# First block: differential heads' queries in 128-row tiles with zero rows for the other map

**Profiler page.** How to read it: one execution, slowest core, us unless ns; L and a number is a source line. 1 busy time by engine, 2 the same in 40 slices (tenths; PEclk the granted TensorE clock), 3 DMA queues, 4 the chain that set the end, 5 groups by cost and what they waited for, 6 DMA issues and landing times.

```text
span 1309.0 us, 18060 instructions
## 1 busy us (share of the span) xinstructions
PE 1186.9 (91%) x7582; PEld 892.0 (68%) x7582; DVE 467.3 (36%) x940; ACT 395.5 (30%) x762; POOL 28.7 (2%) x44
## 2 busy tenths in 40 slices
PE   6999999999999999999999889777779998997865
PEld 5999999777577999999886645332248685443221
DVE  4665544350443565655554201000025613110001
ACT  4533344122353443343255311000123623110001
POOL 0000000100010000000200000000002000000000
PEclk9999999899858999999999999988879998998897
DMA  9644443632101555554384569999985725999996
GB/s 369 251 167 172 183 157 134 214 132 97 65 1 56 202 194 185 176 187 179 112 321 162 193 276 422 423 423 423 423 333 222 308 93 225 423 423 423 423 423 267
DMA packets 45335, 322.69 MB, mean 247 GB/s; under 512 B 5192, under 2 KB 5448, under 8 KB 7104
## 3 DMA queue, kind: packets, MB, share of 16 engines
q1 hardware_dynamic: 43872, 314.71, 60.7%
q0 software_dynamic: 688, 3.69, 0.9%
q10 hardware_dynamic: 688, 3.05, 0.6%
HBM read 320.36 MB, written 3.16 MB: 247 GB/s over the span
## 4 chain that ended last, share of the span: by engine, by line
PE 71%; DMA 21%; DVE 5%; issue 1%; ACT 1%; SPq 1%; ACTq 0%; DVEq 0%
DMA arena<-in_stream 10%; PE bank L1071 10%; PE bank L1073 10%; PE bank L1072 10%; DMA ring<-in_stream 10%; PE bank L1114 7%; PE bank L1081 7%; PE bank L1543 3%; PE bank L1522 3%; PE bank L1125 2%; PE bank L1562 2%; PE bank L1159 2%; PE bank L1135 2%; PE bank L1146 1%; PE bank L1254 1%
## 5 line engine op out<-in xcount | busy, mean ns | idle before, releaser
L1071 PE MATMUL bank<-r_hi,w_hi 128*128 128x272 f32 (+1 forms) x1056 | 303.4, 287 | 8.0 <-DVE w_lo L1675 4.1
L1073 PE MATMUL bank<-r_hi,w_lo 128*128 128x272 f32 (+1 forms) x1056 | 302.9, 287 | 0.0
L1072 PE MATMUL bank<-r_lo,w_hi 128*128 128x272 f32 (+1 forms) x1056 | 302.5, 286 | 0.0
L1071 PEld LDWEIGHTS bank<-r_hi,w_hi 128*128 128x128 f32 x1056 | 201.2, 191 | 8.6 <-DVE w_lo L1675 4.2
L1073 PEld LDWEIGHTS bank<-r_hi,w_lo 128*128 128x128 f32 x1056 | 201.0, 190 | 0.0
L1072 PEld LDWEIGHTS bank<-r_lo,w_hi 128*128 128x128 f32 x1056 | 200.6, 190 | 0.1
L1675 DVE TENSOR_TENSOR w_lo<-ring,w_hi 128x2048 fp32r<-128x2048 f32 x66 | 151.2, 2293 | 126.0 <-ACT w_hi L726 126.0
L726 ACT ACTIVATE w_hi<-ring 128x2048 fp32r<-128x2048 f32 x66 | 126.4, 1916 | 209.4 <-PE bank L1073 209.4
L1114 PE MATMUL bank<-xn,ring 128*128 128x256 f32 (+1 forms) x432 | 101.6, 392 | 0.3 <-DVE xn L1666 0.3
L2047 DVE TENSOR_TENSOR arena<-arena,bank 128x256 f32<-128x256 f32 x16 | 6.7, 421 | 245.9 <-ACT arena L972 245.9
L1114 PEld LDWEIGHTS bank<-xn,ring 128*128 128x128 f32 x432 | 82.5, 194 | 16.7 <-DVE xn L1666 1.7
(11 more groups left out here) (309 smaller groups left out, 1350.4 us busy)
## 6 DMA issues: line engine op xcount, KB each, us to landing
ring<-in_stream SPq DMA_DIRECT2D x160, 1024.0 KB, 5.0
arena<-in_stream SPq DMA_DIRECT2D x68, 1024.0 KB, 26.2
sm<-in_stream SPq DMA_DIRECT2D x18, 1024.0 KB, 26.2
G<-in_stream SPq DMA_DIRECT2D x10, 1024.0 KB, 23.6
w_ukv<-in_stream SPq DMA_DIRECT2D x10, 1024.0 KB, 24.5
sq<-in_stream SPq DMA_DIRECT2D x10, 1024.0 KB, 26.2
xn<-in_stream SPq DMA_DIRECT2D x10, 1024.0 KB, 26.5
mixT<-in_stream SPq DMA_DIRECT2D x8, 1024.0 KB, 26.3
```

What stands on the lines that cost most here:

```text
L1071: mm(dst, hi, r_hi[:, k, 0:T], start=first, stop=False)
L1072: mm(dst, hi, r_lo[:, k, 0:T], start=False, stop=False)
L1073: return mm(dst, lo, r_hi[:, k, 0:T], start=False, stop=last)
```

**Timings so far.**

| what | value |
|---|---|
| median of 3 runs | 1311.61 us (1305.19 to 1312.65) |
| the profiled execution, and its span | 1310.77 us, span 1309.0 us |
| PE busy over the span | 1186.9 us (91%) |
| VectorE, ScalarE, GpSimd busy | 467.3, 395.5, 28.7 us |
| share of PE in the chain that ended last | 71% |
| mean granted clock of PE | 0.942 |

**Reference program.**

```python
qa = rmsnorm(qa.reshape(bsz, length, A_HEADS, 2, A_DK), a_q_norm[l])   # A_HEADS 4, A_DK 64
ka = rmsnorm(ka.reshape(bsz, length, A_HEADS, 2, A_DK), a_k_norm[l])
...
    s = jnp.einsum('bqhmd,bkhmd->bhmqk', q[:, start:stop], k[:, :stop]).astype(jnp.float32)
    s = s * A_SCALE + bias[None, :, None].astype(jnp.float32)
    s = jnp.where(k_pos[None, :] <= q_pos[:, None], s, -jnp.inf)
    p = jax.nn.softmax(s, axis=-1)
    a = p[:, :, 0] - lam * p[:, :, 1]
    outs.append(jnp.einsum('bhqk,bkhd->bqhd', a.astype(v.dtype), v[:, :stop]))
```

**Modification.** The queries of the differential heads get tiles of their own, one for each map. GpSimd clears the other map's 64 rows of them once. VectorE writes the scaled query as two operations of 64 rows where it wrote one of 128 in place. The score matmul of a map then takes all 128 rows of this tile and of the keys. The number of score matmuls and their columns stay as they are.

```diff
--- before.py
+++ after.py
@@ -226,6 +226,8 @@
         a_sb = carve("a_sb", at["s_sb"], 2, 272)
         aT = carve("aT", at["a_sb"], 2, 384)
         gb = carve("gb", at["aT"], 2, 272)
+        qz = carve("qz", AR - KT * T1 - 8 * T2, 2, AH, T2)
+        assert at["gb"] <= AR - KT * T1 - 8 * T2
         score = carve("score", W0, 272)
         rel = carve("rel", W0 + 272, 4, 272)
 
@@ -424,7 +426,7 @@
             L = q0 + nq
             return dict(
                 maps=2, nq=nq, L=L, q0=q0, kind="a", h=h, i=i,
-                score=[[(uT[64 * m:64 * m + 64, h, q0:q0 + nq], uT[64 * m:64 * m + 64, 4 + h, 0:L])] for m in range(2)],
+                score=[[(qz[:, m, h, q0 - NMETA:q0 - NMETA + nq], uT[:, 4 + h, 0:L])] for m in range(2)],
                 bias=block_bias(h, i, nq, L),
                 v=[lambda k, nk: va[0:nk, k, P * h:P * h + P]], base=0, M=P, s=s_sb, a=a_sb, aT=aT,
                 out=mixT[:, h, P * i:P * i + nq])
@@ -604,6 +606,10 @@
                 src = bass.AP(bias_skew.tensor, 127 + ROW * h, [[8 * ROW - 1, P], [1, GX]])
                 pool.dma_start(G[:, h, :], src).then_inc(S("G_loaded"), 16)
 
+
+            nc.gpsimd.memset(qz[64:128, 0, :, :], 0.0).then_inc(S("query_cleared"), 1)
+            nc.gpsimd.memset(qz[0:64, 1, :, :], 0.0).then_inc(S("query_cleared"), 1)
+            pool.wait_ge(S("query_cleared"), 2)
 
             for g in range(*SEG_B):
                 u = units_all[g]
@@ -1283,6 +1289,7 @@
             spread_key(2)
             pe.wait_ge(S("spread_used"), SPREAD_USED[2])
             first_saved(pe, 22)
+            pe.wait_ge(S("query_cleared"), 2)
             scores(0)
             spread_query(2)
             spread_key(3)
@@ -1856,7 +1863,12 @@
                 apply_spread(0, uT[:, 12 + t, :], G_BKV + t, T1)
             for h in range(AH):
                 apply_spread(1 + 2 * h, uT[:, 4 + h, :], G_AK, T1)
-                apply_spread(2 + 2 * h, uT[:, h, NMETA:T1], G_AQ, T2)
+                dve.wait_ge(S("spread_ready"), 3 + 2 * h)
+                for m in range(2):
+                    r = slice(64 * m, 64 * m + 64)
+                    ins = V.scalar_tensor_tensor(qz[r, m, h, :], uT[r, h, NMETA:T1], gn[r, G_AQ:G_AQ + 1],
+                                                 spread_bank(2 + 2 * h)[r, 0:T2], ALU.mult, ALU.mult)
+                ins.then_inc(S("spread_used"), 1)
             for h in range(BH):
                 for t in range(2):
                     apply_spread(9 + h, qlT[:, 2 * h + t, NMETA:T1], G_BQ + t, T2)
```

**Outcome.** The edit saved 0.66% of the run time.

The kernel after takes 1300.58 us (median of 17 runs, 1297.13 to 1306.06) against 1310.96 us before (17 runs, 1300.78 to 1316.24). The ratio is 0.9934, 95% interval [0.9912, 0.9955]: faster by 0.66%, about 8.7 us. (The ratio is formed from all the runs; the two medians as they stand are 10.4 us apart.) The profiled execution after took 1297.13 us, span 1295.3 us. It is the only profile of the kernel after and the fastest of its runs, so the distance of the two profiles, 13.7 us of span, is larger than that of the kernels.

A forecast was written before the change was run, and what follows sets the result against it. The prediction took the first block's attention to be bound by PE at half clock (1.2 GHz). It summed 1.3 us (split writes) + 1.8 (full rows) - 5 (clock returning), about 2 us less: 1310 us, range 1302 to 1318.

The forecast's parts named there:

- The bound: First block's attention, about 337 to 406 us: PE busy almost without a gap at half clock, so bound by PE at 1.2 GHz.
- The step that failed: Query block 1's differential heads, from 358 us: clock expected back at 2.4 GHz near 364, after two full-row heads.
- give back 5 us: Returned clock: remaining differential heads 2.7 us instead of 3.1 (1 us saved), four short latent heads 2.5 instead of 3.5 (4 us).
- The cost of full rows at half clock (1.8 us): Second query block's differential heads: lost overlap of 64-row scores adds 0.9 us each at low clock, nothing at full clock.
- The split writes on VectorE: 338 to 343 us: four more operations of about 0.43 us, PE waiting for them; 1.3 us counted of the 1.7.
- The ceiling: Whole low-clock stretch, 31 us, would give about 13 us at most; more than 1% faster given 0.05.
- The rival with the clock low throughout: Clock stays at half up to 389 us; four heads pay 0.9 us each, plus 1.3 on VectorE: 1316.5 us.

**Why the time fell by more than was forecast.**

The forecast was 1310 us, about 2 us less than before, in a range from 1302 to 1318; the ratio measured is worth 8.7 us less, and the median is 1300.58 us, just under that range (the ratio applied to the 1311.61 us of before that the forecast started from gives 1303.0). The direction was right, and so was what bounds the stretch. The course of the clock was not, and two terms of the sum were sized wrongly.

**The main cause, outright.** Scores over 128 rows keep TensorE's clock at 2.4 GHz through eight heads of the first block's attention which ran at 1.2 GHz before: four differential heads over 272 keys (the wide ones), then four latent heads over 144 keys (the short ones). In the profiles those heads took 25.65 us before and 17.57 us after, 8.1 us less, beside 8.7 us by the ratio of the whole kernels. With the scores put back to 64 rows and everything else of the change kept, they took 25.78 us and the kernel took 1310.19 us, the same as before. With the 64-row scores of before and eight unused 128-row matmuls added, they took 17.80 us and the kernel took 1298.82 us.

**The bound was read rightly.** The prediction said that PE at half clock bounds this stretch. PE was busy for all of 25.65 us at a granted clock of 0.50, and at 1.00 the same heads took 17.57 us, with PE idle for 1.2 of them. The Trainium skill, TensorE: Matmul & The Clock Gate, section "What's actually happening", says that the gate sets the clock by how busy PE has been recently. This trace does not fit if busy is read from the profile's busy column: that was 100% and the clock stayed at half through these heads. What separated the two levels in the runs was the rows of the differential heads' score matmuls, or one more 128-row matmul beside each head's. The latent heads' scores and most of the products with the values took 128 rows in all of the kernels, and that alone did not raise the clock.

**The step that failed: the clock would fall, come back only after two wide heads, and give back 5 us against 1.8 us for the full rows.** That is 3.2 us net for the eight heads, and 8.1 us were measured. In the profile after, the clock never fell ahead of the wide heads: it is 1.00 from the first scores to the last of the eight heads. Full rows in query block 0 alone, whose heads stand before the wide ones, kept the eight heads at full clock in all three profiled executions (17.1 us each). The failure was to look only at the wide heads for the effect. But the avoided fall is the smaller part of the miss. With full rows in the wide heads alone, the clock did fall and came back, as forecast, though already after 3.4 us and one wide head, and the eight heads took 18.68 us: 7.0 us less than before, not 3.2. The avoided fall is worth the 1.1 us from 18.68 to 17.57. The other 3.8 us are sizes: the four wide heads, forecast 0.8 us longer on balance, were 1.7 us shorter even there (10.90 us against 12.61), and the four short ones took 7.8 us where 13.04 had stood, which saves 5.3 us and not 4.

**The cost of full rows at half clock (1.8 us) never arose**, since no wide head ran at half clock in the profile after. The price itself was right: 2.18 us instead of 1.28 where one did. At full clock it was set to nothing, without a row of 64-row scores at that clock, and it is 0.46 us for the four wide heads, 17.57 against 17.11 us with 64 rows there. The same page of the Trainium skill, in its section "Packing small matmuls — row/col tiling", says that matmuls on different row groups run concurrently. The traces agree: four 64-row instructions of 272 columns take 0.73 us at full clock and four over 128 rows 1.18 us. Giving up that overlap made the kernel faster.

**The split writes on VectorE were priced too high**, 1.3 us, on the ground that PE waits for them. The row behind it says the reverse: VectorE stood idle 1.2 us ahead of these operations for PE. With the split writes kept and the scores back at 64 rows, the part of the attention ahead of the wide heads took 21.16 us against 20.90, at the same mean clock of 0.84. VectorE is busy 1.9 us longer with them, but in the profile after PE waited 0.21 us for it.

**The ceiling and the other side.** The 13 us named as the most that the stretch could give were not reached. The rival with the clock low throughout, at 1316 us, did not occur: its condition, wide full-row heads that do not bring the clock back, did not hold in the profile with full rows in those heads alone.

**What is chance in the profiles.** The profile after reaches the attention's first scores 6.4 us early. Its part from there to the wide heads is 2.6 us shorter, and its part from the end of the eight heads to the down projection 1.9 us. Three executions of one and the same kernel (full rows in block 0) gave 18.35, 21.29 and 21.28 us for the first of these parts and 20.79, 23.32 and 23.31 us for the last, and the first scores started anywhere from 332.7 to 334.6 us. So of the 12.5 us by which this stage is shorter in the profiles, only the 8.1 us of the eight heads are shown to belong to the change. They repeat: the clock fell at the wide heads in all three profiles of kernels whose block 0 has 64-row scores and nothing beside them, and in none of the five others.

**What stays open.** The 8.1 us come from single profiles, and they do not add up to every median. Full rows in one block alone save 8.5 us (block 0) and 7.0 us (block 1) in the eight heads, but the medians of those kernels gain only 5 to 6 us and their ratios 0.0025, which for block 1 is not clear of noise. The profiles show the clock falling in the neighbouring parts, and do not show how often. The shortest run of the kernel before, 1300.41 us, is as short as the median after, and was not profiled. Nor was it tried whether fewer matmuls of 128 rows, or unused ones of 64, would do.

**What to carry to other kernels.**

Before packing small matmuls into parts of the array, read the granted clock of the stretch and not only PE's busy time. A stage that is 100% busy at a granted clock of 0.50 may gain from more work: here zero rows, or matmuls that nobody reads, cost 0.5 and 0.7 us in the eight heads (17.57 and 17.80 us against 17.11) and gave back 8. And when a profile shows the clock falling, ask what stands before the fall as well as what could raise it afterwards.

**What was not expected of the hardware.**

A TensorE that is busy without a gap at half clock. Busy time by stretch of the kernel before, around the longest such stretch:

```profile
347.90:358.10 10.20, 8.79 (x38) 3.45 (x36) 2.84 (x17) 5.36 (x18) 0.00 (x0) 1.00 0.56 206
358.10:388.90 30.80, 30.80 (x106) 21.75 (x107) 15.86 (x65) 17.87 (x67) 3.26 (x5) 0.50 0.00 1
388.90:402.50 13.60, 10.70 (x58) 7.62 (x57) 7.05 (x22) 7.34 (x21) 0.76 (x1) 1.00 0.00 0
```

For 30.8 us PE was busy all the time at a granted clock of 0.50, with transposes and matmuls of 64 and of 16 rows among those of 128. It had been idle for 1.4 of the 10.2 us before, and after the clock rose it was busy for 10.7 of 13.6 us at 1.00. The same program on the same input differed by up to 16 us between executions (1296.17 to 1312.11 us with full rows in block 0), and profiled executions of that one kernel show the clock at other levels in the same part (1.00 and 0.84 ahead of the wide heads).
